# A hybrid RWKV-7 / stick-breaking decoder layer on one core: the feed-forward in two phases, its upper product by one level of Strassen's scheme

## The chip, the core and the metric

One Trainium2 chip, one NeuronCore of it. The metric is the time of one execution of the whole layer on the device, in microseconds (us). Engines are named as in the profile: PE is TensorE (PEld its weight loads), DVE is VectorE, ACT is ScalarE, POOL is GpSimd, SP is SyncE, whose queue here only issues DMAs.

## The reference, cut to what matters

```python
h = concatenate([meta_tokens, x])                  # 16 + 1024 tokens, D_MODEL = 1024
p = rmsnorm(h, g_pre_mix) @ w_in                   # 3328 columns
y = concatenate([rwkv7_group(p), stick_breaking_group(p)]) @ w_out
h = h + rmsnorm(y, g_post_mix)
m = rmsnorm(h, g_pre_ffn)                          # (1024, 1024) once the meta tokens are dropped
m = square(relu(m @ w_ffn_up)) @ w_ffn_down        # D_FF = 4096
out = h + rmsnorm(m, g_post_ffn)
```

Everything is float32. The change concerns the last three lines.

## The kernel before, in words

The kernel runs in stages, one after another, with a barrier of all engines between them: norm and transpose, input projection (up to about 374 us of the span), the mixing of both head groups (to about 824 us), a stage after the heads (`stage_post_heads`), the output projection (`stage_out_proj`, lines 1501 to 1680) and the feed-forward (`stage_ffn`, lines 1687 to 1926). There are no due times or planner in the last two: each engine has its own program in the order in which it is written, and semaphores tie them together. An engine that waits holds up all that stands behind it in its program.

**Split operands.** A float32 product is made of three matmuls in the rounded format fp32r. Each operand has a high part (a copy that rounds, made by ACT) and a low part (the operand minus its high part, made by DVE or POOL), and the product is high x high + high x low + low x high. So each 128x128 by 128x512 block costs three matmuls, and each new operand costs one ACT copy and one subtraction.

**Output projection.** Tile by tile of 128 tokens (8 tiles): 48 matmuls, the norm, the sum with x (`h`, also stored to `h_scratch` in DRAM), the second norm, eight transposes, then DVE multiplies the transposed tile by the gain into `xf` (line 1654), ACT copies it to `mh` (line 1607) and POOL subtracts to `ml` (line 1626). `mh` and `ml` hold the high and low part of the transposed input of the feed-forward, 128 channels x 8 channel tiles x 1024 tokens.

**Feed-forward.** The 4096 hidden channels are 32 tiles of 128, taken two at a time: 16 chunks (`FC = 2`). For chunk c, `up(c)` makes four half tiles (2 tiles of 128 channels x 2 halves of 512 tokens), each of 8 channel tiles x 3 matmuls = 24 matmuls (line 1891), so 96 in all. ACT takes the relu out of PSUM (line 1793), DVE squares it (line 1843), ACT copies the high part to `uh` (line 1795), POOL subtracts to `ul` (line 1823). `down(c)` then multiplies the two hidden tiles by the two rows of `w_down`: 16 outputs of 128 tokens x 512 channels, each 2 x 3 = 6 matmuls (line 1899), again 96 in all, into four PSUM banks in turn. DVE adds each output to `all_acc` in SBUF (line 1852), and PE may write a bank again when the add of four outputs before is done. The weights come by two DMAs of 512 KB each for `w_up` and `w_down` per chunk (SP, lines 1748 and 1754); ACT rounds them (lines 1781, 1787) and DVE subtracts (lines 1835, 1840).

PE's order is written out by hand and is what matters here:

```python
up(0, 0, True)
with eng.Fori(0, FF_CHUNKS // 2 - 1) as i:
    up(i * 2 + 1, 1, True)
    down(i * 2, 0)
    up(i * 2 + 2, 0, True)
    down(i * 2 + 1, 1)
up(LAST, 1, False)
ending()
```

Between two `down`s there is always an `up`, so whatever the next `down` needs (`ul`, `wdl`) is made while PE works at another product. In `ending()` the last two chunks are summed in PSUM, so that the last adds, the final norm (lines 1857, 1860) and the stores of the output run beside the 192 last matmuls.

Of the kernel before, what the change touches and what calls it, by code (L numbers as in the profile page):

```python
# [11 lines left out]
P = 128  # L12
# [21 lines left out]
class Mem:  # L34
# [5 lines left out]
    def sb(self, name, shape, dt=F32, side="left"):  # L40
        return self.ctx.enter_context(self.nc.sbuf_tensor(f"{self.stage}_{name}", shape, dt, side=side))

# [1337 lines left out]
V_LG, V_LB, V_SG = 0, 1, 2  # L1380

# [119 lines left out]
def stage_out_proj(nc, y_sb, o_sb, wh, wl, x_dram, gain_row, gain_cols, ident, h_dram, mh, ml):  # L1501
# [3 lines left out]
    with ExitStack() as ctx:  # L1505
# [14 lines left out]
        stored = [m.sem(f"stored{s}") for s in range(2)]  # L1520
        gains_loaded, eps_set = m.sem("gains_loaded"), m.sem("eps_set")
# [9 lines left out]
        def each(eng, split, project, turn):  # L1531


            def call(step, i, j, *more):
                step(i * 2 + j, j % 2, i * 2 * P + j * P, *more)
            call(split, 0, 0)
            call(split, 0, 1)
            call(project, 0, 0, True)
            with eng.Fori(0, TOK_TILES // 2 - 2) as i:
                for j in range(2):  # L1540
                    call(project, i, j + 1, True)
                    call(turn, i, j)
            i = TOK_TILES // 2 - 2
            for j in range(3):
                call(project, i, j + 1, j == 0)
                call(turn, i, j)
            call(turn, i, 3)

        nothing = lambda n, s, c0, more=False: None

        @block.sync
        def _(sp):
            sp.dma_start(gain_r[:, :], gain_row.broadcast_to((P, D))).then_inc(gains_loaded, 16)
            sp.dma_start(gain_c[:, :], gain_cols).then_inc(gains_loaded, 16)
            for s in range(2):
                sp.dma_start(h[s][:, :], x_dram[s * P:(s + 1) * P, :]).then_inc(x_loaded[s], 16)

            def store(n, s, row):
                V.wait(sp, n, "h")
                stand_alone(sp)  # L1560
                sp.dma_start(h_dram[ds(row, P), :], h[s][:, :]).then_inc(stored[s], 16)

            with sp.Fori(0, TOK_TILES // 2 - 1) as i:
                for s in range(2):
                    store(i * 2 + s, s, i * 2 * P + s * P)
                    V.wait(sp, i * 2 + s, "scaled")
                    sp.wait_ge(stored[s], i * 16 + 16)
                    stand_alone(sp)
                    sp.dma_start(h[s][:, :], x_dram[ds(i * 2 * P + (s + 2) * P, P), :]).then_inc(x_loaded[s], 16)
            for s in range(2):  # L1570
                store(TOK_TILES - 2 + s, s, (TOK_TILES - 2 + s) * P)
            for s in range(2):
                sp.wait_ge(stored[s], 16 * (TOK_TILES // 2))

        @block.scalar
        def _(act):
# [5 lines left out]
            def split(n, s, c0):  # L1582
                products.wait(act, n, "all", 2)
                y_high.done(act.activation(yh[s][:, 0:PAIRS, :], y_sb[:, :, ds(c0 + CH, P)], ACT.Copy), "y")
                y_high.done(act.activation(yh[s][:, PAIRS:, :], o_sb[:, :, ds(c0, P)], ACT.Copy), "o")
# [19 lines left out]
            def turn(n, s, c0):  # L1605
                gained.wait(act, n, "all")
                high.done(act.activation(mh[:, :, ds(c0, P)], xf[s][:, :, :], ACT.Copy), "all")
# [3 lines left out]
        def _(pool):  # L1611
# [3 lines left out]
            def split(n, s, c0):  # L1615
                y_high.wait(pool, n, "o")
                stand_alone(pool)
                y_low.done(pool.tensor_tensor(yl[s][:, 0:PAIRS, :], y_sb[:, :, ds(c0 + CH, P)],
                                              yh[s][:, 0:PAIRS, :].bitcast(F32), ALU.subtract), "y")
                y_low.done(pool.tensor_tensor(yl[s][:, PAIRS:, :], o_sb[:, :, ds(c0, P)],  # L1620
                                              yh[s][:, PAIRS:, :].bitcast(F32), ALU.subtract), "o")

            def turn(n, s, c0):
                high.wait(pool, n, "all")
                stand_alone(pool)
                low.done(pool.tensor_tensor(ml[:, :, ds(c0, P)], xf[s][:, :, :], mh[:, :, ds(c0, P)].bitcast(F32),
# [7 lines left out]
        def _(dve):  # L1634
# [5 lines left out]
            def project(n, s, c0, more):  # L1640
# [4 lines left out]
                dve.wait_ge(x_loaded[s], (n - s) * 8 + 16)  # L1645
# [5 lines left out]
            def turn(n, s, c0):  # L1651
                turned.wait(dve, n, "all")
                low.wait(dve, n, "all", 2)
                gained.done(dve.tensor_tensor(xf[s][:, :, :], tp[s][:, :].rearrange("p (k c) -> p k c", k=KD),
# [29 lines left out]
FF_CHUNKS = FF_TILES // FC  # L1684


def stage_ffn(nc, mh, ml, w_up, w_down, acc, h_dram, gain_row, out_dram):
# [3 lines left out]
    with ExitStack() as ctx:  # L1691
        m = Mem(nc, ctx, "ffn")
        raw_u = [m.sb(f"raw_u{f}", [P, KD, P]) for f in range(FC)]
        raw_d = [m.sb(f"raw_d{f}", [P, D]) for f in range(FC)]
        wuh = [m.sb(f"wuh{f}", [P, KD, P], F32R) for f in range(FC)]
        wul = [m.sb(f"wul{f}", [P, KD, P], F32R) for f in range(FC)]
        wdh = [m.sb(f"wdh{s}", [P, FC, D], F32R) for s in range(2)]
        wdl = [m.sb(f"wdl{s}", [P, FC, D], F32R) for s in range(2)]
        uh = [m.sb(f"uh{s}", [P, FC, SEQ], F32R) for s in range(2)]
        ul = [m.sb(f"ul{s}", [P, FC, SEQ], F32R) for s in range(2)]  # L1700
        relu = [m.sb(f"relu{s}", [P, 512]) for s in range(2)]
        ups = [m.ps(f"up{b}") for b in range(4)]
        downs = [m.ps(f"down{b}") for b in range(4)]
        gain = m.sb("gain", [P, D])

        square = raw_d[0]
        h = [raw_u[s][:, :, :].rearrange("p k c -> p (k c)") for s in range(2)]
        ss = m.sb("ss", [P, TOK_TILES])
        eps = m.sb("eps", [P, 1])
        HALVES = 2 * FC  # L1710
        OUTS = TOK_TILES * 2
        LAST = FF_CHUNKS - 1
        u_loaded = [m.sem(f"u_loaded{f}") for f in range(FC)]
        d_loaded = [m.sem(f"d_loaded{f}") for f in range(FC)]
        h_loaded = [m.sem(f"h_loaded{s}") for s in range(2)]
        stored = [m.sem(f"stored{s}") for s in range(2)]
        zeroed, gain_loaded = m.sem("zeroed"), m.sem("gain_loaded")
        wu_high, wu_low, wd_high, wd_low = (Tally(m.sem(name), FC) for name in ("wu_high", "wu_low", "wd_high", "wd_low"))
        up_done, relu_done, squared, u_high, u_low = (Tally(m.sem(name), HALVES) for name in (
            "up_done", "relu_done", "squared", "u_high", "u_low"))  # L1720
        down_done, added = Tally(m.sem("down_done"), OUTS, back=2), Tally(m.sem("added"), OUTS)
# [4 lines left out]
        def chunks(eng, up, down, ending):  # L1726

            up(0, 0, True)
            with eng.Fori(0, FF_CHUNKS // 2 - 1) as i:
                up(i * 2 + 1, 1, True)  # L1730
                down(i * 2, 0)
                up(i * 2 + 2, 0, True)
                down(i * 2 + 1, 1)
            up(LAST, 1, False)
            ending()

        def nothing(*_):
            pass

        @block.sync  # L1740
        def _(sp):
            def load_up(c, first=False):
                for f in range(FC):
                    if not first:
                        wu_low.wait(sp, c, f - FC)
                        stand_alone(sp)
                    src = w_up[c * FC + f] if first else w_up[ds(c * FC + f, 1)].squeeze(0)
                    sp.dma_start(raw_u[f][:, :, :], src).then_inc(u_loaded[f], 16)

            def load_down(c):  # L1750
                for f in range(FC):
                    wd_low.wait(sp, c, f - FC)
                    stand_alone(sp)
                    sp.dma_start(raw_d[f][:, :], w_down[ds(c * FC + f, 1)].squeeze(0)).then_inc(d_loaded[f], 16)

            load_up(0, first=True)
            with sp.Fori(0, LAST) as i:
                load_down(i)
                load_up(i + 1)
            load_down(LAST)  # L1760
            sp.dma_start(gain[:, :], gain_row.broadcast_to((P, D))).then_inc(gain_loaded, 16)
            wu_low.wait(sp, LAST, FC - 1)
            for t in range(2):
                sp.dma_start(h[t], h_dram[t * P:(t + 1) * P, :]).then_inc(h_loaded[t], 16)
            for t in range(TOK_TILES):
                sp.wait_ge(finished, t + 1)
                sp.dma_start(out_dram[t * P:(t + 1) * P, :], acc[:, t, :]).then_inc(stored[t % 2], 16)
# [6 lines left out]
        def _(act):  # L1774
            for x in (wu_high, wd_high, relu_done, u_high):
                x.open(act)

            def up_high(c, f):
                act.wait_ge(u_loaded[f], c * 16 + 16)
                up_done.wait(act, c, 2 * f + 1 - HALVES)  # L1780
                act.activation(wuh[f][:, :, :], raw_u[f][:, :, :], ACT.Copy).then_inc(wu_high.sem, 1)  # L1781

            def up(c, s, more):
                for f in range(FC):
                    act.wait_ge(d_loaded[f], c * 16 + 16)
                    down_done.wait(act, c, -OUTS - 1)
                    act.activation(wdh[s][:, f, :], raw_d[f][:, :], ACT.Copy).then_inc(wd_high.sem, 1)  # L1787
                for j in range(HALVES):
                    f, half = divmod(j, 2)
                    cols = slice(half * 512, half * 512 + 512)  # L1790
                    up_done.wait(act, c, j)
                    u_low.wait(act, c, j - 2)
# [207 lines left out]
```

## Time and profile before

| what | value |
|---|---|
| time, median of 3 runs | 1708.51 us (1704.17 to 1711.22) |
| the profiled execution's own time | 1703.76 us |
| its span, first to last instruction | 1702.0 us |
| mean granted TensorE clock | 0.970 |
| PE, DVE, ACT, POOL busy, share of the span | 92%, 49%, 41%, 22% |
| first matmul of the feed-forward, last one | 993.59 us, 1692.91 us |

The span is shorter than the execution's own time by 1.8 us, which lie outside of the first and the last instruction. Busy shares are means over stages with different limits. A matmul's record is the time from its start to its modelled end, and the records of successive matmuls overlap.

### The profile page before, as it was taken

The numbers are of one execution on the slowest core, as the hardware profiler recorded it, in microseconds if no ns is written. First come the engines' busy times: TensorE is split into PE (matmuls) and PEld (weight loads), VectorE is DVE, ScalarE is ACT, GpSimd is POOL, SyncE is SP. The second block draws the span as 40 slices with busy tenths as digits, with TensorE's granted clock in tenths as the row PEclk, the third lists the DMA queues.
The fourth block names the chain that finished last, engine by engine and source line by source line (L and its number), as shares of the span: only waits on it lengthen the run. The fifth ranks groups of instructions, "written<-read, shape, count | busy, mean of one in ns | idle before, by whom it ended". The sixth has DMA issues, their size and how long they took to land. (4 is left out here: it accounts for less than half of the span.)

```text
span 1702.0 us, 38257 instructions
## 1 busy us (share of the span) xinstructions
PE 1565.4 (92%) x15700; PEld 1309.4 (77%) x15700; DVE 831.0 (49%) x1225; ACT 702.2 (41%) x1235; POOL 373.9 (22%) x419
## 2 busy tenths in 40 slices
PE   4999999977989889999849869999999999999997
PEld 3999999975767667777438758888888888888886
DVE  5133334425877667776644424444444444444436
ACT  6144434425777668777634432112222222222222
POOL 6432333321222122221014331111111111111110
PEclk7999999998999999999969979999999999999999
DMA  3334463555414132111422131111111111111104
GB/s 130 121 129 141 153 206 119 174 172 132 114 46 99 35 80 53 47 47 25 112 75 89 74 122 62 50 49 49 49 49 49 49 49 49 49 49 49 62 0 173
DMA packets 63345, 143.97 MB, mean 85 GB/s; under 512 B 6112, under 2 KB 33248, under 8 KB 63216
## 3 DMA queue, kind: packets, MB, share of 16 engines
q1 hardware_dynamic: 59472, 128.26, 24.9%
q10 hardware_dynamic: 3744, 13.85, 2.0%
q8 instruction: 99, 1.62, 0.4%
q14 instruction: 30, 0.25, 0.0%
HBM read 104.51 MB, written 37.57 MB: 83 GB/s over the span
## 5 line engine op out<-in xcount | busy, mean ns | idle before, releaser
L1852 DVE TENSOR_TENSOR all_acc<-all_acc,ffn_down 128x512 f32<-128x512 f32 x240 | 161.2, 685 | 121.6 <-PE ffn_down L1899 121.2
L618 PE MATMUL inproj_acc<-xn_xh,inproj_wh 128*128 128x346 f32 (+1 forms) x624 | 207.8, 333 | 8.4 <-DVE inproj_wl L539 8.4
L1891 PE MATMUL ffn_up<-all_mh,ffn_wuh 128*128 128x512 f32 x512 | 200.5, 392 | 11.4 <-DVE ffn_wul L1835 11.4
L1823 POOL TENSOR_TENSOR ffn_ul<-ffn_relu,ffn_uh 128x512 fp32r<-128x512 f32 x64 | 82.9, 1295 | 575.9 <-ACT ffn_uh L1795 575.9
L618 PE MATMUL inproj_acc<-xn_xh,inproj_wl 128*128 128x346 f32 (+1 forms) x624 | 201.4, 323 | 0.0
L618 PE MATMUL inproj_acc<-xn_xl,inproj_wh 128*128 128x346 f32 (+1 forms) x624 | 201.3, 323 | 0.0
L1891 PE MATMUL ffn_up<-all_ml,ffn_wuh 128*128 128x512 f32 x512 | 200.3, 391 | 0.0
L1891 PE MATMUL ffn_up<-all_mh,ffn_wul 128*128 128x512 f32 x512 | 200.3, 391 | 0.0
L1899 PE MATMUL ffn_down<-ffn_wdh,ffn_uh 128*128 128x512 f32 x512 | 199.8, 390 | 0.0
L1899 PE MATMUL ffn_down<-ffn_wdl,ffn_uh 128*128 128x512 f32 x512 | 199.5, 390 | 0.0
L1899 PE MATMUL ffn_down<-ffn_wdh,ffn_ul 128*128 128x512 f32 x512 | 199.5, 390 | 0.0
L1843 DVE TENSOR_TENSOR ffn_relu<-ffn_relu 128x512 f32<-128x512 f32 x64 | 44.3, 693 | 219.7 <-ACT ffn_relu L1793 219.7
L1787 ACT ACTIVATE ffn_wdh<-ffn_raw_d 128x1024 fp32r<-128x1024 f32 x32 | 32.2, 1052 | 266.0 <-PE ffn_down L1899 265.0
L618 PEld LDWEIGHTS inproj_acc<-xn_xh,inproj_wh 128*128 128x128 f32 x624 | 118.0, 189 | 12.1 <-ACT inproj_wh L472 8.8
L1793 ACT ACTIVATE ffn_relu<-ffn_up 128x512 f32<-128x512 f32 x64 | 38.3, 599 | 203.8 <-PE ffn_up L1891 203.8
L1891 PEld LDWEIGHTS ffn_up<-all_mh,ffn_wuh 128*128 128x128 f32 x512 | 96.8, 189 | 31.9 <-DVE ffn_wul L1835 11.8
L618 PEld LDWEIGHTS inproj_acc<-xn_xl,inproj_wh 128*128 128x128 f32 x624 | 118.1, 189 | 3.3 <-issue 1.9
L618 PEld LDWEIGHTS inproj_acc<-xn_xh,inproj_wl 128*128 128x128 f32 x624 | 118.2, 189 | 0.0
L539 DVE TENSOR_TENSOR inproj_wl<-xn_raw,inproj_wh 128x1024 fp32r<-128x1024 f32 x27 | 33.1, 1227 | 165.5 <-ACT inproj_wh L472 165.5
L1899 PEld LDWEIGHTS ffn_down<-ffn_wdh,ffn_uh 128*128 128x128 f32 x512 | 96.1, 188 | 22.0 <-DVE all_acc L1852 2.6
L481 ACT ACTIVATE inproj_out<-inproj_acc 128x346 f32<-128x346 f32 (+1 forms) x78 | 35.7, 458 | 186.9 <-PE inproj_acc L618 186.9
L1891 PEld LDWEIGHTS ffn_up<-all_mh,ffn_wul 128*128 128x128 f32 x512 | 96.7, 189 | 20.2
(251 smaller groups left out, 3413.5 us busy)
## 6 DMA issues: line engine op xcount, KB each, us to landing
ffn_raw_u<-in_w_up SPq DMA_DIRECT2D x32, 512.0 KB, 3.3
ffn_raw_d<-in_w_down SPq DMA_DIRECT2D x32, 512.0 KB, 4.2
xn_raw<-in_w_in SPq DMA_DIRECT2D x28, 512.0 KB, 4.4
p_scratch<-inproj_out ACTq DMA_DIRECT2D x26, 520.0 KB, 2.7
chunk_scratch<-inproj_fields SPq DMA_DIRECT2D x4, 2720.0 KB, 9.3
mix_swp<-chunk_scratch SPq DMA_DIRECT2D x34, 256.0 KB, 5.1
inproj_rkv<-p_scratch SPq DMA_DIRECT2D x14, 520.0 KB, 4.6
mix_fld<-chunk_scratch SPq DMA_DIRECT2D x17, 384.0 KB, 3.8
```

Source lines behind the costliest of these rows:

```text
L481: group_read.done(act.activation(out[s][:, col:col + size], acc[g][:, 0:size], ACT.Copy), f"{g}")
L539: w_low.done(dve.tensor_tensor(wl[s][:, :, :], raw[s][:, :, :], wh[s][:, :, :].bitcast(F32), ALU.subtract), "all")
L618: last = pe.matmul(acc[g][:, 0:size], w[s][:, kt, :], xx[:, kt, col:col + size], start=(kt == 0 and j == 0), stop=(kt == KD - 1 and j == 2))
L1787: act.activation(wdh[s][:, f, :], raw_d[f][:, :], ACT.Copy).then_inc(wd_high.sem, 1)
L1793: act.activation(relu[j % 2][:, :], ups[j][:, :], ACT.Relu).then_inc(relu_done.sem, 1)
L1823: pool.tensor_tensor(ul[s][:, f, cols], relu[j % 2][:, :], uh[s][:, f, cols].bitcast(F32), ALU.subtract).then_inc(u_low.sem, 1)
L1843: dve.tensor_tensor(relu[j % 2][:, :], relu[j % 2][:, :], relu[j % 2][:, :], ALU.mult).then_inc(squared.sem, 1)
L1852: dve.tensor_tensor(part, part, downs[o % 4][:, :], ALU.add).then_inc(added.sem, 1)
L1891: last = pe.matmul(ups[j][:, :], w[f][:, k, :], xx[:, k, cols], start=(k == 0 and jj == 0), stop=(k == KD - 1 and jj == 2))
L1899: last = pe.matmul(downs[o % 4][:, :], u[s][:, f, t * P:(t + 1) * P], w[s][:, f, g * 512:g * 512 + 512], start=(first and f == 0 and jj == ...
```

## The change

Three things, all in the last two stages.

1. **Upper product.** The 16 chunks of `up` become 16 pairs of hidden tiles. Pair 0 is computed as before, from blocks: an output (128 channels x 512 tokens) is the sum of two block products, and a block product is 4 channel tiles x 3 = 12 matmuls. Each of the pairs 1 to 15 is taken by one level of Strassen's scheme in Winograd's form: the weights are four blocks (2 tiles x 2 halves of the input channels), the activations are four blocks (2 halves of the channels x 2 halves of the tokens), and the four outputs come from seven block products in place of eight. The four sums of activations `T1` to `T4` (each 128 x 2048) are made once; the four sums of weights `S1` to `S4` (each 128 x 512) are made for every pair. All sums and their high and low parts are made by DVE and ACT. The products 1, 6, 5 and 3 are added up in one PSUM bank, and ACT copies what stands in the bank after 1, 6 and 5 (`p1`, `u2`, `u4`).
2. **Two phases.** All pairs come first; relu and square of each output go to the DRAM tensor `u_scratch`. Then the 16 chunks of `down` come one behind the other, with both `w_down` and the hidden tiles loaded from DRAM, high parts by ACT and low parts by DVE. POOL has no work left in this stage. `all_acc` is no longer set to zero: the first chunk is copied. It lies over `mh` and `ml`, and the split operands of the lower product lie over `T1` to `T3` and a part of `mh` and `ml`.
3. **Output projection.** The loop is written out, `mh` and `ml` are laid out by halves of the tokens, and SP also stores each `xf` tile to the DRAM tensor `xt_scratch` (512 KB, in pieces of 512 bytes on the DRAM side). The stage ends when these stores have landed. The feed-forward loads the four activation blocks from there into the place of `tl` (four DMAs of 1 MB). All loops of the feed-forward are written out too.

The diff, cut to its core. PE's program:

```diff
+            def block_product(o, out, xh, xl, start, stop):
+                for kt in range(KH):
+                    for j, (w, x) in enumerate(((ah, xh), (ah, xl), (al, xh))):
+                        last = pe.matmul(out[:, :], w[:, o, kt, :], x[:, kt, :], ...)
+                return last
...
+            for f in range(FC):
+                for k in range(2):
+                    first(f, k)
+            one(1)
+            two(1)
+            for q in range(1, LASTP + 1):
+                six(q)
+                seven(q)
+                five(q)
+                if q < LASTP:
+                    one(q + 1)
+                    three(q)
+                    two(q + 1)
+                    four(q)
+                else:
+                    ready(0)
+                    down(0, range(0, 2))
+                    three(q)
+                    dve_out.wait(pe, "sum", 0, 0, LASTP)
+                    down(0, range(2, 4))
+                    four(q)
+            down(0, range(4, OUTS))
+            for n in range(1, LAST - 1):
+                ready(n)
+                down(n, range(OUTS))
+            ready(LAST - 1)
+            for o in range(4):
+                bank_free(LAST - 1, o)
+                products(LAST - 1, o, True, False)
+            ready(LAST)
...
+            def ready(n):
+                pe.wait_ge(d_low, (n + 1) * FC)
+                pe.wait_ge(u_low, (n + 1) * FC)
+            def bank_free(n, o):
+                if n or o >= 4:
+                    pe.wait_ge(added, n * OUTS + o - 3)
```

DVE's program, at the start of the stage, for a pair, and in the second phase:

```diff
+            for f in range(FC):
+                for j in range(2):
+                    of_raw((A11, A12, S4, A22)[2 * f + j], 0, f, j)
+            sums(1)
+            sums_of_x()
+            of_sum(S3, 1)
+            of_sum(S1, 1)
+            low_of_x(T1)
+            low_of_x(T3)
+            low_of_x(T2)
+            of_raw(A11, 1, 0, 0)
+            of_raw(A12, 1, 0, 1)
+            low_of_x(T4)
+            fourth_sum(1)
+            of_sum(S2, 1)
+            of_sum(S4, 1)
+            of_raw(A22, 1, 1, 1, -1.0)
+            for q in range(1, LASTP + 1):
+                if q > 1:
+                    fourth_sum(q)
+                    of_sum(S2, q)
+                    of_sum(S4, q)
+                c11(q)
+                if q < LASTP:
+                    of_raw(A11, q + 1, 0, 0)
+                    of_raw(A12, q + 1, 0, 1)
+                if q > 1:
+                    c21(q - 1)
+                    of_raw(A22, q, 1, 1, -1.0)
...
+                if q < LASTP:
+                    sums(q + 1)
+                else:
+                    for f in range(FC):
+                        hidden_low(0, f)
+                c22(q)
+                if q < LASTP:
+                    of_sum(S3, q + 1)
+                    of_sum(S1, q + 1)
...
+            for o in range(4):
+                add(0, o)
+            c21(LASTP)
+            for n in range(LAST - 1):
+                for o in range(OUTS):
+                    if n or o >= 4:
+                        add(n, o)
+                    if o % 4 == 3:
+                        j = o // 4
+                        (down_low if j < FC else hidden_low)(n + 1, j % FC)
+            for f in range(FC):
+                down_low(LAST, f)
+            for f in range(FC):
+                hidden_low(LAST, f)
```

`of_raw` and `of_sum` make a low part from a block of the loaded weights or from a sum (one 128x512 instruction each), `sums` makes `S1`, `S3`, `S2`, `fourth_sum` makes `S4`, `c11`, `c21` and `c22` make an output (a sum and a relu-with-square, two instructions each; ACT makes the fourth output), `down_low` and `hidden_low` make a low part of 128x1024. `ready(n)` waits for all four of them. ACT's rounding for the second phase, the loads that feed it, and the new store:

```diff
+            def down_high(n):
...
+                else:
+                    act.wait_ge(down_done, (n - 1) * OUTS)
                 for f in range(FC):
+                    act.wait_ge(d_loaded[f], 16 * (n + 1))
+                    act.activation(dh[n % 2][:, f, :], raw_d[f][:, :], ACT.Copy).then_inc(d_high, 1)
...
+            store(LASTP, 0, 1)
+            store(LASTP, 1, 0)
+            for n in range(1, FF_CHUNKS):
+                load_d(n)
+                load_u(n)
...
+            def turn(n, s, c0):
+                gained.wait(sp, n, "all")
+                stand_alone(sp)
+                sp.dma_start(xt_dram[c0 // HALF, :, :, c0 % HALF:c0 % HALF + P], xf[s][:, :, :]).then_inc(xf_stored[s], 16)
```

`hidden_high(n)` does the same for the hidden tiles. `load_d(n)` waits until `down_low(n - 1, f)` has read the buffer, `load_u(n)` until `hidden_low(n - 1, f)` has.

## Rows read from the trace of the kernel before

**Rows 1.** The page: busy us of each engine, share of the span, instructions
```profile
PE 1565.4 (92%) x15700; PEld 1309.4 (77%) x15700; DVE 831.0 (49%) x1225; ACT 702.2 (41%) x1235; POOL 373.9 (22%) x419
```

**Rows 2.** Windows: busy us (x) of PE PEld DVE ACT POOL, PEclk, DMA, GB/s
```profile
989.00:992.00 3.00, 0.00 (x0) 0.00 (x0) 0.00 (x0) 0.78 (x1) 3.00 (x1) 0.50 1.03 343
1061.60:1649.80 588.20, 588.20 (x2594) 485.80 (x2593) 250.40 (x318) 120.49 (x164) 71.21 (x55) 1.00 0.15 47
```

**Rows 3.** Groups by line, FFN stage: busy us, mean ns, idle before
```profile
L1891 PE MATMUL ffn_up<-all_mh,ffn_wuh 128*128 128x512 f32 x512 | 200.5, 392 | 11.4 <-DVE ffn_wul L1835 11.4
L1852 DVE TENSOR_TENSOR all_acc<-all_acc,ffn_down 128x512 f32<-128x512 f32 x240 | 161.2, 685 | 121.6 <-PE ffn_down L1899 121.2
L1843 DVE TENSOR_TENSOR ffn_relu<-ffn_relu 128x512 f32<-128x512 f32 x64 | 44.3, 693 | 219.7 <-ACT ffn_relu L1793 219.7
L1840 DVE TENSOR_TENSOR ffn_wdl<-ffn_raw_d,ffn_wdh 128x1024 fp32r<-128x1024 f32 x32 | 37.8, 1222 | 6.0 <-ACT ffn_wdh L1787 6.0
L1793 ACT ACTIVATE ffn_relu<-ffn_up 128x512 f32<-128x512 f32 x64 | 38.3, 599 | 203.8 <-PE ffn_up L1891 203.8
```

**Rows 4.** The chain that ended last: start us, us, what
```profile
1061.65 21.76 PE ffn_up L1891 x96
...
1083.41 21.81 PE ffn_down L1899 x96
...
1649.78 43.53 PE ffn_down L1899 x192
```

**Rows 5.** Timeline at TensorE's last matmul: start us, us, what [idle]
```profile
1692.91 0.39 PE L1899 MATMUL ffn_down<-ffn_wdh,ffn_ul 128*128 128x512 f32 x1
1693.33 0.69 DVE L1852 TENSOR_TENSOR all_acc<-all_acc,ffn_down 128x512 f32<-128x512 f32 x1 [1.70 <-PE ffn_down L1899]
1693.94 1.28 DVE L1857 SCALAR_TENSOR_TENSOR all_acc<-all_acc,ffn_ss,ffn_gain 128x1024 f32<-128x1024 f32 x1
```

**Rows 6.** The timeline at the end of the output projection
```profile
982.22 1.23 DVE L1654 TENSOR_TENSOR oproj_xf<-oproj_tp,oproj_gain_c 128x1024 f32<-128x1024 f32 x1 [0.93 <-PE oproj_tp L1678]
982.53 4.64 POOL L1626 TENSOR_TENSOR all_ml<-oproj_xf,all_mh 128x1024 fp32r<-128x1024 f32 x2 [9.46 <-ACT all_mh L1607]
```

**Rows 7.** DMA issues: transfer, queue, count, KB each, median us to landing
```profile
ffn_raw_u<-in_w_up SPq DMA_DIRECT2D x32, 512.0 KB, 3.3
...
chunk_scratch<-inproj_fields SPq DMA_DIRECT2D x4, 2720.0 KB, 9.3
```

**Rows 8.** The timeline at the start of the FFN stage
```profile
987.47 0.82 SPq L1748 DMA_DIRECT2D ffn_raw_u<-in_w_up  x2
...
991.22 1.06 ACT L1781 ACTIVATE ffn_wuh<-ffn_raw_u 128x1024 fp32r<-128x1024 f32 x1 [6.68 <-DMA ffn_raw_u<-in_w_up]
992.30 2.50 DVE L1835 TENSOR_TENSOR ffn_wul<-ffn_raw_u,ffn_wuh 128x1024 fp32r<-128x1024 f32 x2 [4.32 <-ACT ffn_wuh L1781]
992.49 1.06 ACT L1781 ACTIVATE ffn_wuh<-ffn_raw_u 128x1024 fp32r<-128x1024 f32 x1 [0.22 <-DMA ffn_raw_u<-in_w_up]
...
993.59 0.79 PE L1891 MATMUL ffn_up<-all_mh,ffn_wuh 128*128 128x512 f32 x1 [11.40 <-DVE ffn_wul L1835]
...
998.84 0.39 PE L1891 MATMUL ffn_up<-all_mh,ffn_wuh 128*128 128x512 f32 x1
```

**Rows 9.** Windows with short pauses of TensorE, and its clock
```profile
616.50:619.90 3.40, 1.82 (x32) 1.48 (x32) 3.34 (x7) 2.80 (x9) 1.90 (x2) 1.00 0.00 0
619.90:623.30 3.40, 3.40 (x79) 2.95 (x76) 0.47 (x2) 1.27 (x5) 0.29 (x1) 0.50 0.03 5
841.80:845.20 3.40, 2.23 (x3) 1.18 (x4) 1.18 (x1) 3.34 (x5) 0.00 (x0) 0.50 0.00 0
1691.70:1695.00 3.30, 1.59 (x8) 0.98 (x6) 1.67 (x2) 0.95 (x1) 0.00 (x0) 1.00 0.91 305
1695.00:1698.50 3.50, 0.00 (x0) 0.00 (x0) 3.43 (x4) 0.70 (x4) 0.00 (x0) 1.00 0.37 151
```

**Rows 10.** TensorE's timeline in the stage after the heads
```profile
842.97 9.90 PE L1440 MATMUL post_sums<-post_ors,all_ones_bd 128*128 128x512 f32 x16 [3.77 <-ACT post_rs L1457]
```

More of the change, by code:

```diff
@@ L1698, in stage_ffn @@
[L1698 to L1707, printed above, removed]
+        raw = [[m.sb(f"raw{b}{f}", [P, KD, P]) for f in range(FC)] for b in range(2)]
@@ L1716, in stage_ffn @@
         stored = [m.sem(f"stored{s}") for s in range(2)]
[L1717 to L1721, printed above, removed]
+        eps_set, gain_loaded = m.sem("eps_set"), m.sem("gain_loaded")
@@ L1724, in stage_ffn, with load_w @@
         block = ctx.enter_context(nc.Block())
[L1726 to L1738, printed above, removed]
         @block.sync
         def _(sp):
-            def load_up(c, first=False):
+            def load_w(q):
@@ L1756, in _, with store @@
[L1756 to L1762, printed above, removed]
+                    sp.dma_start(raw[q % 2][f][:, :, :], w_up[q * FC + f]).then_inc(w_loaded[q % 2], 16)
+            def store(q, f, k):
+                out_of(q, f, k).wait(sp, "out", f, k, q)
+                sp.dma_start(u_dram[q * FC + f][:, k * HALF:(k + 1) * HALF], c[f][k][:, :]).then_inc(c_stored[f][k], 16)
@@ new lines, in fourth_sum, with output @@
+            def fourth_sum(q):
+                if q > 1:
+                    product.wait(dve, 3, q - 1)
+                else:
+                    product.wait(dve, "plain", 3)
+                summed.wait(dve, S2, q)
+                summed.done(dve.tensor_tensor(sums_f[:, S4], w_block(q, 0, 1), sums_f[:, S2], ALU.subtract), S4, q)
+                summed.wait(dve, S4, q)
+            def output(f, k, q, left, right):
+                tile = c[f][k][:, :]
+                dve.wait_ge(c_stored[f][k], 16 * q)
+                dve_out.done(dve.tensor_tensor(tile, left, right, ALU.add), "sum", f, k, q)
+                dve_out.wait(dve, "sum", f, k, q)
+                dve_out.done(dve.scalar_tensor_tensor(tile, tile, 0.0, tile, ALU.max, ALU.mult), "out", f, k, q)
@@ new lines, in first, with one @@
+            def first(f, k):
+                out = plain[2 * f + k]
+                for j in range(2):
+                    o = (A11, A12, S4, A22)[2 * f + j]
+                    low.wait(pe, o, 0)
+                    last = block_product(o, out, *own(j, k), j == 0, j == 1)
+                product.done(last, "plain", 2 * f + k)
+            def one(q):
+                low.wait(pe, A11, q)
+                if q == 1:
+                    act_out.wait(pe, "sum", 0, 1, 0)
+                elif q > 2:
+                    act_out.wait(pe, "sum", 0, 1, q - 2)
+                product.done(block_product(A11, X[q % 2], *own(0, 0), True, True), 1, q)
@@ new lines, in two, with six @@
+            def two(q):
+                low.wait(pe, A12, q)
+                if q == 2:
+                    act_out.wait(pe, "sum", 1, 0, 0)
+                elif q > 2:
+                    dve_out.wait(pe, "sum", 0, 0, q - 2)
+                product.done(block_product(A12, Y[q % 2], *own(1, 0), True, True), 2, q)
+            def six(q):
+                low.wait(pe, S2, q)
+                low.wait(pe, "T", T2)
+                copied.wait(pe, "p1", q)
+                product.done(block_product(S2, X[q % 2], th[:, T2], tl[:, T2], False, True), 6, q)
@@ L1896, in products, with three, four @@
+            def three(q):
+                low.wait(pe, S4, q)
+                copied.wait(pe, "u4", q)
+                product.done(block_product(S4, X[q % 2], *own(1, 1), False, True), 3, q)
+            def four(q):
+                low.wait(pe, A22, q)
+                low.wait(pe, "T", T4)
+                dve_out.wait(pe, "sum", 1, 1, q)
+                product.done(block_product(A22, V[q % 2], th[:, T4], tl[:, T4], False, True), 4, q)
+            def products(n, o, start, stop):
                 t, g = divmod(o, 2)
```

507 lines of the change are left out of this document (343 added, 164 removed).

## The prediction

> **What bounds the kernel now.** I read the page first: TensorE is busy for 92% of the span, the next engine for 49% [rows 1]. Then the chain that ended last: in the feed-forward it is TensorE alone, in pieces of 21.76 us (96 matmuls of `up`) and 21.81 us (96 of `down`), each beginning where the one before ends (1061.65 + 21.76 = 1083.41) [rows 4]. So the stage costs what its matmuls cost, and a matmul less is time less. The reader should take the price from the pieces, not from the groups: the groups say 392 ns for a matmul [rows 3], but 21.76 / 96 = 0.2267 us is the step from one to the next, and 588.2 us hold 2594 of them, 0.2268 each [rows 2]. The records overlap. The Trainium skill, "Trainium Kernel Development and Optimization", section "Performance Expectations", warns of just this: busy time of matmuls is a bad metric because they are pipelined; whoever takes the 392 ns sees a gain of 70 us in this change and forecasts a clearly faster kernel.
>
> Ahead of the stage TensorE stands idle for 11.4 us, and its first 12 matmuls take 998.84 - 993.59 = 5.25 us in place of 12 x 0.2267 = 2.72 us [rows 8]: they run at the lower level of the clock (1.2 GHz). That is 2.5 us for a restart from a long pause.
>
> **Matmuls removed.** Before, `up` has 16 x 96 = 1536. After: pair 0 has 96, and 15 pairs have 7 x 12 = 84 each, 1260; 1356 in all. 180 x 0.2267 = **-40.8 us**. `down` keeps its 1536.
>
> **The Strassen pairs, do they keep TensorE fed?** A pair is 84 x 0.2267 = 19.04 us, a block product 2.72 us. VectorE has 17 instructions of 128x512 per pair (4 sums of weights, 7 low parts, 3 outputs x 2): 17 x 0.69 = 11.7 us [rows 3]. ScalarE has 12 (7 high parts, 3 copies, relu, square): 12 x 0.60 = 7.2 us [rows 3]. The order matters more than the sum, so I followed both programs with `six(q)` at 0. Product 5 ends at 8.2; `sums(q + 1)` waits for it, then `c22` and two low parts: VectorE is through at 13.1. Product 3 ends at 13.6 and frees `S4`; `fourth_sum` and the low part of `S2` are ready at 15.0, and `six(q + 1)` wants them at 19.0. `u2` is copied at 3.4 (wanted at 5.4), `u4` at 8.8 (wanted at 10.9), the sum in `c22` done at 11.0 (wanted by `four` at 16.3). On SP the next weights stand behind the store of `c22`, go out at about 12 and land by 17, needed by VectorE at 27. Least slack 2 us. **0 us**, hidden under the matmuls. In `up` before, 4 products with a wait ahead of each still make 96 steps in 21.76 us, so the wait at the head of each block product is not costed either.
>
> **Written out instead of looped.** The Trainium skill, "Runtime: NRT & Kernel Launch", section "Instruction fetch mechanics", says a taken branch can cost a fetch and that kernels prefer full unrolling; by it the new text could only gain. The trace has nothing to give: pieces abut across loop turns, and the 192 last matmuls, straight text, take 43.53 us, 0.2267 each too [rows 4]. **0 us.**
>
> **End of the output projection.** The last `xf` is ready at 983.45, the last `ml` at 987.17 [rows 6]. SP now stores `xf` from 983.5 on. A price for 1024 pieces of 512 bytes is not in the trace. From below: 3.3 us, a 512 KB transfer in long pieces. From above: 2176 pieces of 1280 bytes took 9.3 us [rows 7], so 1024 pieces 4.4 us and about 1.2 us fixed, 5.6. I take 4.5, the middle, since size and count both argue: it lands at 988.0, **+0.8 us** (0 to +1.9).
>
> **Start of the feed-forward.** Now both weight tiles must be there ahead of the first rounding: the second lands 5.0 us after the first issue (992.47), then 0.60 + 0.69 us of half-size instructions and the gaps between them: first matmul at +6.4 us where it was 993.59 - 987.47 = 6.1. **+0.3 us.** Pair 0 keeps TensorE for 96 x 0.2267 + 2.5 = 24.3 us, to 30.7. Behind it, `one(1)` waits for the low part of `A11`, which stands on VectorE behind all work on the activations. Their 4 MB follow 2 MB of weights: 6.3 MB at the 343 GB/s of [rows 2] are 18.3 us, with 2.3 us until the first bytes flow: 20.6. Then four dependent sums of 128x2048. From 685 ns for 512 and 1222 ns for 1024 [rows 3] I extend to 2.3 us each: 29.9. Low parts of `S3` and `S1`, 1.3; of `T1`, `T3`, `T2`, 3 x 2.25 = 6.8; of `A11`, 0.7: ready at 38.7. **+8.0 us** (6 to 12, as the loads come). After this pause TensorE restarts at the lower clock as in [rows 8]: **+2.5 us** (1.7 to 3.4). `A12`, `T4`, `S2`, `S4`, `A22` follow at 0.7 to 2.3 us each, ahead of the matmuls.
>
> **Between the phases.** `ready(0)` is met in time (6.9 against 8.2 in pair 15). But `load_d(1)` stands on SP behind the store of `c21(15)`, which is ready 1.6 us after `four(15)`; the load lands 4.1 us later, 1.05 us of rounding [rows 8], 1.22 us of `down_low(1, 0)`: 8.0 us. VectorE waits there, with `add(0, 4)` behind it (done at 8.7), and TensorE wants that bank after 4 outputs x 1.36 = 5.4 us. **+3.3 us.** Does the clock fall? A pause of 3.77 us [rows 10] brought the lower level (841.8 to 845.2) [rows 9]; 3.3 is nearest to it, so I count 3.4 us at the lower level, as the fall at 619.9 lasted: **+1.7 us** (0 to 2.5).
>
> **The second phase.** Here a cover is gone. Chunks of `down` follow each other, and `ready(n + 1)` waits for `hidden_low(n + 1, 1)`, which VectorE does after `add(n, 15)`, the add of the last output. So TensorE must stop between chunks: 0.42 us from the start of the last matmul to the add, 0.61 until the next instruction starts [rows 5], 1.22 for the low part [rows 3], 0.05 until TensorE starts (as from the first of the two instructions at 992.30, which ends near 993.55, to 993.59 [rows 8]), about 0.1 for a weight load that nothing covers, less the step of 0.23: 2.2 us. It happens for n = 0 to 13: 14 x 2.2 = **+30.8 us** (2.0 to 2.5 each, 28 to 35). All else in a chunk is early: ScalarE's four roundings and the last load end about 5 us into the chunk.
>
> **End.** `ready(15)` comes after 4 outputs, 5.4 us; the load of the last hidden tile (3.7), rounding and low part need 6.0: **+0.6 us**. The tail after the last matmul is the same work. The small waits at the heads of `down` go, 14 x 0.05: **-0.7 us**.
>
> **Sum.** -40.8 + 0.8 + 0.3 + 8.0 + 2.5 + 3.3 + 1.7 + 30.8 + 0.6 - 0.7 = **+6.5 us**. The profiled execution took 1703.76 us, 4.75 below the median of 1708.51; the same difference goes on either, so I expect a span of 1708.5 and a median of 1715.0 us, +0.4%. A measurement of this kernel can tell about 0.5%, 8.5 us, from no change.
>
> **Rival A, slower: the clock falls in the pauses between chunks.** In 616.5 to 619.9 TensorE was busy for 1.82 of 3.40 us and the lower level followed for 3.4 us; in 1691.7 to 1695.0 it was busy for 1.59 of 3.30 us and the clock stayed [rows 9]. A pause of 2.2 us lies between that and the 3.77 that fell. Each fall like that at 619.9 costs 1.7 us: with 2 of 14 the time passes +8.5, with 5 it is 1723.5, with all 1739. I forecast no falls because the stretch with large matmuls, the nearest in kind, held. Chance 0.20.
>
> **Rival B, slower: a pair stalls TensorE.** If VectorE's instructions stretch or weights come late by more than the slack, each of 15 pairs loses 1 to 2 us: 1730 to 1745. For it: VectorE runs its list in order, and one late item holds all behind it. Against: 7 us of it are free in each pair. Chance 0.10. **Late start**, loads of 12 us more: 1725, chance 0.03.
>
> **Rival C, faster: the pauses are covered.** Were the last low part released before `add(n, 15)`, 30.8 us would go and 1684 us would stand. The written order speaks against it. Chance 0.07. **Rival D: a block product costs more than 12 steps**, an uncovered weight load at each of 105 heads, 0.1 us: 1725.5. The pieces of `up` speak against it. Chance 0.02.
>
> **How the numbers follow.** The forecast has 0.58, of it 0.43 within 0.5% (1700.0 to 1717.0) and 0.15 slower, for its bounds reach from -2 to +17 and it lies near the edge. A gives 0.19 slower and 0.01 the same, B 0.09 and 0.01, the late start 0.03 and D 0.02 slower, C 0.07 faster. Faster 0.07, same 0.45, slower 0.48. The range runs from 1703 (the terms at their lower ends, 1706.5, and half the spread of the three runs) to 1734 (most of A, the low end of B); C and the rest of A and B are left out.
>
> **What would show it.** Right: products of 12 matmuls in 2.72 us and pairs in 19.04; one pause of about 8 us ahead of `one(1)`; 14 pauses of about 2.2 us, released by the low part of the second hidden tile on VectorE, with chunks 24.0 us apart; a pause near 3 us soon after the last pair. Wrong: clock below full inside the second phase (A), waits on VectorE or ScalarE within pairs (B), chunks 21.8 us apart (C).

## The result and the profile after

| | before | after |
|---|---|---|
| time, median of 20 runs | 1708.33 us (1702.77 to 1712.16) | 1713.38 us (1705.39 to 1724.69) |
| ratio, 95% interval | | 1.0031, 1.0019 to 1.0042 |
| span of the profiled execution | 1702.0 us | 1716.3 us |
| PE, DVE, ACT, POOL busy, share of the span | 92%, 49%, 41%, 22% | 90%, 56%, 43%, 17% |

The change adds 0.31%, about 5 us, where 6.5 us were forecast. The interval lies above 1: a kernel with 180 matmuls less is a little slower. The two spans are 14.3 us apart, but 5.9 of that lies ahead of the feed-forward: its first DMA goes out at 993.39 us in place of 987.47 [rows 8], in stages which the change leaves alone or, for the output projection, in which experiment e8 finds nothing. It varies from one execution to the next: in e4, whose earlier stages are those of after, it goes out at 987.86. From that first DMA to the end it is 714.5 us before and 722.9 us after, +8.4 us. That is still more than the 5 us between the medians, since the profiled execution of after is a long one (1718.24 us).

The page of the kernel after, its first part:

```profile
PE 1537.1 (90%) x15520; PEld 1282.0 (75%) x15520; DVE 960.5 (56%) x1428; ACT 742.7 (43%) x1303; POOL 283.5 (17%) x354
```

The chain that ended last, of the kernel after, in the columns of [rows 4], cut to the parts that speak:

```profile
1010.80 2.30 DVE ffn_tl_f L2046
...
1028.66 283.07 PE ffn_bank L2152 x1236
...
1323.43 0.70 DVE ffn_c L2026
1324.15 0.32 SPq L1819
...
1324.51 4.95 DMA ffn_raw_d<-in_w_down
1329.54 1.06 ACT ffn_th L1905
1330.63 1.23 DVE ffn_tl L2061
1331.85 0.61 DVE all_mh_f L2113
...
1371.87 1.96 issue
1373.83 22.04 PE ffn_bank L2217 x96
1395.87 1.96 issue
1397.83 22.04 PE ffn_bank L2217 x96
...
1663.21 3.55 DMA ffn_raw_u<-u_scratch
...
1669.24 38.34 PE ffn_bank L2217 x168
```

In the feed-forward before, the chain is TensorE alone from its first matmul to its last; now it runs over other engines in three places: ahead of product 1 (the loads and sums of the activations), between the phases, and in the last chunk (the load of the last hidden tile). Read from the top: 1236 matmuls of the Strassen pairs take 283.07 us, 0.229 each, with the part at the lower clock in it; inside them no other engine appears, so the pairs never starve TensorE. At 1323 the chain leaves TensorE: the last output of the last pair, its store on SP, the load of chunk 1 behind it, a rounding, a low part, the add that gives a bank back. From 1371.87 on the same two pieces alternate, 1.96 us of pause and 22.04 us of matmuls, 24.00 us a chunk where [rows 4] have 21.81.

Who waited for whom, TensorE in the feed-forward after (total us, times, longest):

```profile
PE ffn_bank L2217 <- issue: 27.5, 14, 2.0
PE ffn_bank L2152 <- DVE ffn_al L1996: 16.7, 2, 11.6
PE ffn_bank L2217 <- DVE all_mh_f L2113: 4.5, 1, 4.5
PE ffn_bank L2217 <- DVE ffn_tl L2065: 0.3, 1, 0.3
```

The view puts the 14 pauses down to "issue", as if nothing had been waited for. The timeline around one of them shows what it was:

```profile
1371.48 0.39 PE L2217 MATMUL ffn_bank<-ffn_th,ffn_tl 128*128 128x512 f32 x1
1371.91 0.69 DVE L2116 TENSOR_TENSOR all_ml_f<-all_ml_f,ffn_bank 128x512 f32<-128x512 f32 x1 [0.67 <-PE ffn_bank L2217]
1372.51 1.22 DVE L2065 TENSOR_TENSOR ffn_tl<-ffn_raw_u,ffn_th 128x1024 fp32r<-128x1024 f32 x1
1373.83 0.47 PE L2217 MATMUL ffn_bank<-all_mh,ffn_th 128*128 128x512 f32 x1 [1.96 <-issue]
```

The last matmul of a chunk starts at 1371.48; the add takes its result at 1371.91; the low part of the next hidden tile (`hidden_low`) runs from 1372.51 to 1373.73; TensorE starts 0.1 us later. It is 2.35 us from start to start. Less the step of 0.23, and with 0.08 for a first matmul that is longer, the pause costs 2.2 us, where the view counts 1.96.

TensorE's clock after, in the windows around each longer pause (columns of [rows 2]):

```profile
1004.00:1007.00 3.00, 3.00 (x15) 2.47 (x14) 0.00 (x0) 0.96 (x2) 0.00 (x0) 1.00 1.03 431
...
1027.40:1034.30 6.90, 5.64 (x13) 4.45 (x14) 6.56 (x8) 1.27 (x3) 0.00 (x0) 0.51 0.35 133
...
1331.20:1338.10 6.90, 5.59 (x13) 4.43 (x14) 4.94 (x8) 2.75 (x3) 0.00 (x0) 0.51 0.57 180
1344.90:1348.30 3.40, 1.44 (x8) 0.89 (x6) 2.51 (x3) 1.99 (x3) 0.00 (x0) 1.00 0.12 48
1348.30:1351.70 3.40, 3.40 (x8) 2.67 (x9) 0.60 (x1) 0.96 (x2) 0.00 (x0) 0.50 0.50 153
```

After the pause ahead of product 1 (5.11 us) and after the one between the phases (4.46 us) the clock is at the lower level until 1034.3 and 1338.1, and 13 matmuls take 5.6 us where 13 steps of 0.2267 are 2.9. Two of the 14 pauses between chunks are followed by a fall too, the one here and one at 1447.3, each for 3.4 us.

### The profile page after: what moved, and what is told of

It reads as the page before. It is cut to its first block and busy times, and to the rows that moved or that the text cites. A ratio compares the mean times of both kernels' runs of the same rounds, so it can differ in the third digit from the quotient of the medians.

```text
span 1716.3 us, 37087 instructions
## 1 busy us (share of the span) xinstructions
PE 1537.1 (90%) x15520; PEld 1282.0 (75%) x15520; DVE 960.5 (56%) x1428; ACT 742.7 (43%) x1303; POOL 283.5 (17%) x354
## 5 line engine op out<-in xcount | busy, mean ns | idle before, releaser
L2217 PE MATMUL ffn_bank<-all_mh,ffn_th 128*128 128x512 f32 x256 | 101.4, 396 | 18.2 <-issue 13.7
L2217 PE MATMUL ffn_bank<-ffn_th 128*128 128x512 f32 x256 | 101.7, 397 | 14.1 <-issue 13.7
L2217 PE MATMUL ffn_bank<-ffn_tl,ffn_th 128*128 128x512 f32 x256 | 101.0, 395 | 0.0
L2217 PE MATMUL ffn_bank<-ffn_th,ffn_tl 128*128 128x512 f32 x256 | 100.7, 393 | 0.0
L2217 PE MATMUL ffn_bank<-all_ml,ffn_th 128*128 128x512 f32 x256 | 100.6, 393 | 0.0
L2217 PE MATMUL ffn_bank<-all_mh,ffn_tl 128*128 128x512 f32 x256 | 100.6, 393 | 0.0
L2152 PE MATMUL ffn_bank<-all_mh,ffn_ah 128*128 128x512 f32 x212 | 84.7, 399 | 16.7 <-DVE ffn_al L1996 16.7
L2152 PE MATMUL ffn_bank<-ffn_th,ffn_ah 128*128 128x512 f32 x240 | 93.4, 389 | 0.0
L2152 PE MATMUL ffn_bank<-ffn_tl,ffn_ah 128*128 128x512 f32 x240 | 93.4, 389 | 0.0
L2152 PE MATMUL ffn_bank<-ffn_th,ffn_al 128*128 128x512 f32 x240 | 93.4, 389 | 0.0
```

What stands on the lines that cost most here:

```text
L2152: last = pe.matmul(out[:, :], w[:, o, kt, :], x[:, kt, :], start=(start and kt == 0 and j == 0), stop=(stop and kt == KH - 1 and j == 2), ...
L2217: last = pe.matmul(downs[o % 4][:, :], u[n % 2][:, f, t * P:(t + 1) * P], w[n % 2][:, f, g * HALF:(g + 1) * HALF], start=(start and f == 0 ...
```

## The experiments

Each ratio is to the kernel before, run on the same chip; a difference in us is the difference of ratios to 1.0031, times 1708.

**e1: the last low part is no longer behind the last add.**

```diff
-                    if o % 4 == 3:
-                        j = o // 4
+                    if o % 3 == 0 and o and o < 13:
+                        j = o // 3 - 1
```

> The four low parts of the next chunk are made after adds 3, 6, 9 and 12 of a chunk, not after 3, 7, 11 and 15; nothing else is changed. Theory (the last low part, standing behind the last add, makes the 14 pauses): the pauses of 2.2 us go, and with them the clock falls in them; 31 to 34 us less than the changed kernel's 1713.4, 1680 us, 0.984 of the kernel before; chunks 21.8 us apart in place of 24.0. Rival 1 (the pause is really the wait for a free bank or for the last load, and the low part only stands last): the pauses stay at 1.5 to 2.2 us, 1705 to 1713 us. Rival 2 (VectorE becomes the late one inside a chunk, since a low part now stands behind two adds): waits of 0.5 us move into the chunk, gain of half, about 1697 us.

Measured: 1679.52 us, ratio 0.9833 (0.9811 to 0.9854), 33.8 us less than after. The chunks, in the windows and in the waits of TensorE from 1340 us on:

```profile
1340.00:1668.00 328.00, 327.53 (x1446) 270.88 (x1445) 228.65 (x295) 67.49 (x85) 0.00 (x0) 1.00 0.32 106
PE ffn_bank L2217 <- DVE ffn_tl L2065: 0.5, 1, 0.5
```

TensorE is busy for 327.5 of 328 us, 1446 matmuls at 0.2268 each, and one wait of 0.5 us is left, at the last chunk. The theory holds, and both rivals fall: no wait for a bank or for a load stood behind the low part, and none moved into the chunk.

**e2: two low parts behind the last add.**

```diff
-                    if o % 4 == 3:
-                        j = o // 4
-                        (down_low if j < FC else hidden_low)(n + 1, j % FC)
+                    for j in {3: [0], 7: [1], 15: [2, 3]}.get(o, []):
+                        (down_low if j < FC else hidden_low)(n + 1, j % FC)
```

> The third low part is moved behind the last add too, so that two stand there. Theory (each instruction behind the last add costs its own length): 14 x 1.14 us = 16 us more than 1713.4, 1729 us, if the clock holds as it mostly did in pauses of 2.2 us. Rival (a pause of 3.3 to 3.4 us brings the lower clock, as the pause of 4.5 us did between the phases): each of 14 pauses costs 1.7 to 2.8 us more on top, 1753 to 1768 us, and the profile shows a fall in most of the 14. Rival 2 (something else bounds the pause, such as the last load, and the low parts only stand beside it): no change, 1713 us.

Measured: 1742.56 us, ratio 1.0203 (1.0181 to 1.0225), 29.4 us more than after. That is between the theory and its rival, and the windows of two pauses say why:

```profile
1370.00:1373.40 3.40, 0.30 (x2) 0.28 (x2) 2.96 (x3) 2.00 (x2) 0.00 (x0) 1.00 0.15 20
1373.40:1376.80 3.40, 3.40 (x16) 2.77 (x16) 1.29 (x2) 0.91 (x1) 0.00 (x0) 1.00 0.87 293
1395.30:1398.70 3.40, 0.40 (x2) 0.39 (x3) 2.89 (x3) 1.94 (x2) 0.00 (x0) 1.00 0.17 42
1398.70:1402.10 3.40, 3.40 (x10) 2.62 (x9) 0.69 (x1) 1.06 (x1) 0.00 (x0) 0.50 0.85 265
```

Every pause is 3.10 us long, 1.14 more than in the kernel after, so 14 x 1.14 = 16.0 us. After the first of these two the clock stays (16 matmuls in the 3.4 us that follow), after the second it falls (10 matmuls). The profile has a fall in 10 of the 14, each 3.4 us long. Each is worth 1.6 us, for the 96 matmuls behind such a pause take 23.65 us and without the fall 22.04:

```profile
1398.30 23.65 PE ffn_bank L2216 x96
```

That is 16 us, less the 3.2 of the two falls after, and 16.0 + 16 - 3.2 = 28.8. So the theory had the length of the pauses right and was wrong that the clock mostly holds. The rival had a fall in most of the pauses right; its time was too high, since it priced a fall in each of the 14, at 1.7 to 2.8 us.

**e3: the loads of chunk 1 go out ahead of the last two stores.**

```diff
+            load_d(1)
+            load_u(1)
             store(LASTP, 0, 1)
             store(LASTP, 1, 0)
-            for n in range(1, FF_CHUNKS):
+            for n in range(2, FF_CHUNKS):
```

> SP issues the loads of chunk 1 ahead of the last two stores of the first phase; nothing else is changed. Theory (those loads stand behind the store of the last output, and VectorE with its adds behind them): the pause of 4.5 us between the phases goes, and the 2.8 us at the lower clock after it: 7.4 us less than 1713.4, 1706 us, 0.9985 of before; with one more or less fall of the clock between the chunks, 1704 to 1708. Rival (TensorE waits there for ScalarE, which is late with the fourth output and the roundings): the pause shrinks to 2 or 3 us only, gain 1 to 3 us, 1711 us.

Measured: 1707.37 us, ratio 0.9993 (0.9977 to 1.0009), 6.5 us less than after. SP's queue and the chain, in this kernel:

```profile
1313.19 1.01 SPq L1825 DMA_DIRECT2D ffn_raw_d<-in_w_down  x2
...
1317.48 5.97 SPq L1819 DMA_DIRECT2D u_scratch<-ffn_c  x2
```

```profile
1318.88 2.72 PE ffn_bank L2154 x12
1321.60 16.32 PE ffn_bank L2219 x72
1337.92 1.96 issue
```

The loads go out at 1313, ahead of the stores, and the last product and the 72 matmuls behind it abut. The pause between the phases is gone, and the forecast of 7.4 us lies inside the interval. The rival falls: TensorE does not wait for ScalarE there.

**e4: at the start, the low parts in the order in which they are wanted.**

```diff
+            of_raw(A11, 1, 0, 0)
+            of_raw(A12, 1, 0, 1)
+            low_of_x(T2)
+            fourth_sum(1)
+            of_sum(S2, 1)
             of_sum(S3, 1)
-            of_sum(S1, 1)
-            low_of_x(T1)
             low_of_x(T3)
-            low_of_x(T2)
-            of_raw(A11, 1, 0, 0)
-            of_raw(A12, 1, 0, 1)
-            low_of_x(T4)
-            fourth_sum(1)
-            of_sum(S2, 1)
+            of_sum(S1, 1)
+            low_of_x(T1)
             of_sum(S4, 1)
+            low_of_x(T4)
```

(The list in `ffn_orders`, which tells the other engines in what order the low parts come, changes with it.)

> At the start VectorE makes the low parts of A11 and A12 of pair 1 right after the sums of the activations, then those in the order in which products 6, 7, 5, 3 and 4 want them; nothing else is changed. Theory (the low part of A11 stands behind three low parts of activations, 6.8 us): the pause of 5.1 us ahead of product 1 goes and with it 2.8 us at the lower clock: 8.1 us less than 1713.4, 1705 us, 0.998 of before, and no pause over 0.5 us in pair 1. Rival (the loads of the activations are what is late, and the order only decides who waits): product 1 starts on time, but product 6 or 7 waits 2 to 4 us, gain 1 to 4 us, 1710 us.

Measured: 1703.12 us, ratio 0.9984 (0.9969 to 0.9999), 8.0 us less than after. The chain in this kernel has one piece for pair 0 and all pairs up to the last:

```profile
994.29 304.36 PE ffn_bank L2152 x1332
```

1332 matmuls in 304.36 us, and no wait of TensorE between 994.3 and 1100 us. The sums of the activations still start only when their loads have landed, 17.6 us after the first DMA of the stage (17.4 in the kernel after), so late loads alone do not make TensorE wait: the slack behind them was taken by three low parts of 2.3 us that nobody wanted yet.

**e5: the three edits of order together.**

> The three edits of order together: low parts after adds 3, 6, 9 and 12, loads of chunk 1 ahead of the last two stores, low parts of A11 and A12 first at the start. Theory (the terms are independent, and what is left is the gain of the 180 matmuls less small terms): 31 + 2 + 7.4 + 8.1 = 48 us less than 1713.4, 1665 us, 0.975 of the kernel before, which is the 40.8 us of the matmuls and about 2 us more or less by the clock. Rival (VectorE, now at 56 percent, or the queue of SP turns one of the edits into a new wait): 1675 to 1685 us.

Measured: 1669.22 us, ratio 0.9761 (0.9735 to 0.9787): 46.1 us less than after, 40.8 us less than the kernel before. This version beats both kernels. The parts alone gave 33.8 + 6.5 + 8.0 = 48.3 us, so they add up within the intervals. The rival, a new wait made by one of the edits, falls: of TensorE's waits in the whole feed-forward only the one at its start and 0.5 us in the last chunk are left.

```profile
PE ffn_bank L2154 <- DVE ffn_al L1998: 11.6, 1, 11.6
PE ffn_bank L2219 <- DVE ffn_tl L2067: 0.5, 1, 0.5
```

**e6: product 7 computed twice over**, so 12 matmuls more in each of 15 pairs and nothing else.

```diff
+                block_product(S3, V[q % 2], th[:, T3], tl[:, T3], True, True)
                 product.done(block_product(S3, V[q % 2], th[:, T3], tl[:, T3], True, True), 7, q)
```

> In each of the 15 pairs product 7 is computed twice over into the same bank, 12 matmuls more per pair, 180 in all, with no other work added. Theory (a matmul is worth the step of 0.2267 us): 40.8 us more than 1713.4, 1754 us, 1.027 of before. Rival (a matmul is worth the length of its record, 0.39 us): 70 us more, 1783 us. Rival 2 (the pairs are bound by VectorE or by the loads and TensorE has slack in them): under 20 us more, 1733 us or less.

Measured: 1755.96 us, ratio 1.0269 (1.0247 to 1.0290), 40.7 us more than after. In the chain of this kernel:

```profile
1035.76 319.04 PE ffn_bank L2152 x1405
```

1405 matmuls at 0.2271 us. The step is the price, not the record of 0.39 us, and the pairs are bound by TensorE alone.

**e7: the three edits of order, and product 7 twice.** The feed-forward has its 3072 matmuls of before again.

> The three edits of order together, and product 7 computed twice over, so that the feed-forward has its 3072 matmuls of before again but in the new arrangement: two phases, activations through DRAM, all sums made. Theory (the arrangement costs nothing once its waits are gone, and the scheme's gain is the count of matmuls alone): 40.8 us more than with the three edits, and the same as the kernel before within 0.3 percent, 1709 us, 1.000. Rival (something of the arrangement itself costs time, as the sums on VectorE or 2 MB of traffic per pair, and product 7 twice over partly hides in it): under 1700 us, 0.995 or less.

Measured: 1708.18 us, ratio 1.0006 (0.9991 to 1.0020). TensorE has the same two waits as in e5 (11.6 and 0.5 us). So two phases, traffic through DRAM, copies and sums cost nothing that can be measured once the order is right (the interval leaves room for -1.5 to +3.4 us), and the gain of e5 is the count of matmuls.

**e8: the new output projection alone**, in the kernel before; the edit is the part of the diff in `stage_out_proj`, and the feed-forward indexes `mh` and `ml` by halves.

> The kernel before with the new output projection alone: written out, mh and ml laid out by halves, each transposed tile also stored to DRAM; the feed-forward is that of before and does not read the stored tiles. Theory (the stage still ends with the last subtraction on GpSimd, and the store of the last tile lands beside it): 0 us, 1708 us, 1.000, and 5.25 us from the start of the last multiplication into xf to the first DMA of the next stage, as before. Rival (the stage ends when the last store lands): that stretch is 6 to 7 us, 1709 to 1710 us. Rival 2 (text without loops costs or gains by itself, by fetching or by branches left out): over 5 us either way.

Measured: 1707.41 us, ratio 0.9997 (0.9981 to 1.0012). Its timeline at the end of the stage:

```profile
985.77 2.67 SPq L1569 DMA_DIRECT2D xt_scratch<-oproj_xf  x2
986.63 1.23 DVE L1656 TENSOR_TENSOR oproj_xf<-oproj_tp,oproj_gain_c 128x1024 f32<-128x1024 f32 x1 [0.93 <-PE oproj_tp L1680]
986.93 4.64 POOL L1626 TENSOR_TENSOR all_ml<-oproj_xf,all_mh 128x1024 fp32r<-128x1024 f32 x2 [9.46 <-ACT all_mh L1607]
991.88 0.81 SPq L1750 DMA_DIRECT2D ffn_raw_u<-in_w_up  x2
```

From the last multiplication (986.63) to the first DMA of the next stage (991.88) it is 5.25 us, as before (982.22 to 987.47) [rows 6, 8]. GpSimd ends at 991.57. The last store is issued at 987.9 and lands at 991.4, so GpSimd is the later one by 0.2 us only. Text without loops costs nothing and gains nothing that can be measured in this stage (-3.2 to +2.0 us).

## Why the prediction held, and where its terms missed

The terms, with what the trace after has for each (a pause counted from start to start, less the step):

| term | forecast | in the trace after |
|---|---|---|
| 180 matmuls less | -40.8 | -40.8 (e6: +40.7 for 180 more) |
| stores at the end of the output projection | +0.8 | 0.0 (e8) |
| first matmul of the feed-forward | +0.3 | +0.2 |
| wait ahead of product 1 | +8.0 | +5.3 |
| lower clock after it | +2.5 | +2.7 |
| wait between the phases | +3.3 | +4.6 |
| lower clock after it | +1.7 | +2.6 |
| 14 pauses between chunks | +30.8 | 14 x 2.2 = +30.8 |
| falls of the clock in them | 0 | 2 x 1.6 = +3.2 |
| last chunk | +0.6 | +0.6 |
| small waits gone | -0.7 | -0.7 |
| restart at the start of the stage | 0 | -0.6 |

The right column makes +7.9 us, against +8.4 from the first DMA to the end of the span. It describes one execution. The experiments give three of the costs by medians: 33.8 us for the pauses between chunks (e1; forecast 30.8), 6.5 for the place between the phases (e3; forecast 3.3 + 1.7 = 5.0), 8.0 for the start (e4; forecast 8.0 + 2.5 = 10.5).

**What held.** The price of a matmul, from the pieces of the chain and not from the groups: e6 measures it. The Trainium skill, "Trainium Kernel Development and Optimization", section "Performance Expectations", calls matmul busy time a bad metric for how close a kernel is to roofline (its bound), because matmuls are pipelined. The traces agree: PE is busy for 28 us less after, while the kernel is slower. That the pairs keep TensorE fed: 283 us without another engine in the chain. That 14 pauses take the place of the cover that `up` gave: the place, the count and the size of 2.2 us, and e1 takes them away. Of that size, the 0.1 us for an uncovered weight load had no row behind it in the forecast; the trace has 0.1 from the end of the low part to the matmul, and 0.08 more for that matmul. That unrolling is worth nothing that can be measured here: e8 has no loop in the output projection and is at 0.9997, e7, with the feed-forward written out too, is at 1.0006. The Trainium skill, "Runtime: NRT & Kernel Launch", section "Instruction fetch mechanics", says that a taken branch forces a fetch, and so a stall, when its target is not in the two pages at hand; whether a loop of the kernel before has such a branch no run here shows.

**What missed, by size.** The wait ahead of product 1 was forecast at 8.0 us and cost 5.3. The step was the time of the loads: 6.3 MB at the 343 GB/s of [rows 2] gave 20.6 us, but the last landed 17.4 us after the first issue (1010.80 less 993.39). [rows 2] show the rate of the first transfers of the stage, while the window of after has 431 GB/s, and with the same 2.3 us until the first bytes flow, 6.3 MB in 17.4 us are 417 GB/s; why the later ones run faster is open. The sums on VectorE began that much sooner, and the pause is shorter for it. The mechanism, and the order that makes the wait, are those of the forecast (e4). The stores at the end of the output projection were forecast at +0.8 and cost nothing: I took 4.5 us, the middle of two bounds, and in e8 the last store took 3.5, near the short one of 3.3, and was hidden beside GpSimd's subtraction. The wait between the phases was forecast at 3.3 and cost 4.6, since the load landed 5.3 us after the last output was ready (1324.13 to 1329.46) where I had 4.1; the same pause is 3.40, 3.47, 3.82 and 5.09 us long in e1, e2, e4 and e6, so it varies from one execution to the next. The clock after it was booked with one short fall, 1.7 (0 to 2.5), and was a long one, 2.6. Here the forecast read too little of the case that it called nearest, the pause of 3.77 us: [rows 9] stop at 845.2, but in the next window of the kernel before the clock is still at the lower level, so that fall lasted 6.8 us and not 3.4.

```profile
845.20:848.60 3.40, 3.40 (x5) 1.35 (x4) 3.33 (x4) 3.37 (x4) 0.00 (x0) 0.50 0.00 0
```

**What was left out of the sum.** The forecast counted no fall of the clock in the 14 pauses and gave that a chance of 0.20 as rival A, "with 2 of 14 the time passes +8.5". There were 2 in this trace, worth 3.2 us, and e2 shows that pauses only 1.14 us longer bring one in 10 of 14, so the forecast stood near an edge that its rows did not show. The errors at the start of the stage offset them. That the total is so near is partly luck, because the misses have both signs: -2.7, -0.8 and -0.6 against +1.3, +0.9 and +3.2.

**The rivals.** A came true in part, as told. B (a pair stalls TensorE) did not, by e6, nor D (a block product costs more than its steps), by e7. C (the pauses are covered) did not either: the pauses stand in the trace, and e1 removes them. The late start did not come, for the loads landed sooner than forecast.

## What to carry to other kernels

When a product is made cheaper by moving its neighbour away, ask what that neighbour was covering: here `up` hid the making of the operands of `down`, and one low part, put down behind the last add of each chunk, cost 31 of the 41 us that the 180 matmuls less had saved, 34 with the falls of the clock. What the next block waits for must not stand behind the last result of the block before, and a list of instructions on one engine should follow the order in which their results are wanted. Take the price of a matmul from the step between starts, and look at the timeline when a view says that a pause has no cause.

## What the runs showed of the hardware

A pause of 1.96 us on TensorE between long runs of matmuls at the full clock was followed by a fall in 4 cases of 56 (2 after, 2 in e3, none in e4 and e6), one of 3.10 us in 10 of 14 (e2), and each of these falls lasted 3.4 us. The longer pauses between the phases were all followed by one: for 3.4 us after pauses of 3.40, 3.47 and 3.82 us (e1, e2, e4), for about 6.9 us after pauses of 4.46 and 5.09 us (after, e6), as after that of 5.11 us ahead of product 1. So a short pause has a price that varies from one execution to the next. That this makes the wider spread of the times after (19 us over 20 runs, 9 us before) was not tested, and e8 speaks against it as the only cause: its feed-forward has none of these pauses, and its 12 runs spread over 12 us.

The DMAs that SP issues moved 431 GB/s in a stretch of the load of activations (1004 to 1007 us), where [rows 2] have 343. A store of 512 KB in pieces of 512 bytes takes 4.2 us (median of 8 in the kernel after; 3.5 for the last one in e8), where one in long pieces takes 2.6:

```profile
h_scratch<-oproj_h SPq DMA_DIRECT2D x8, 512.0 KB, 2.6
xt_scratch<-oproj_xf SPq DMA_DIRECT2D x8, 512.0 KB, 4.2
```
